# Low part of the last output weight chunk on VectorE, and walks chosen anew with shifts of single steps

## What was changed

One line takes the low part of the last chunk of the output weight (`WO[-1]`) from GpSimd to VectorE. `queue()` adds to the place of each step a shift of that step on that engine alone, from a new table `ENUDGE`, and asserts that steps of one kind keep their order among themselves. The tables `AT`, `NUDGE` and `SHIFT` have new numbers; `NUDGE` grew from about 120 to several hundred entries, and `ENUDGE` is new. The instructions are otherwise the same.

```diff
-    return what == "wo" and not DVE_LO[0] <= WOJ[kb, c] < DVE_LO[1]
+    return what == "wo" and not DVE_LO[0] <= WOJ[kb, c] < DVE_LO[1] and (kb, c) != WO[-1]
...
-        return t + SHIFT.get(f"{engine} {GROUP.get(kind, kind)}", 0.0), i
-
-    return [PLAN[i] for i in sorted(range(len(PLAN)), key=place)]
+        return t + SHIFT.get(f"{engine} {GROUP.get(kind, kind)}", 0.0) + ENUDGE.get((engine,) + s, 0.0), i
+
+    steps = sorted(range(len(PLAN)), key=place)
+    behind = {}
+    for i in steps:
+        kind = "chunk" if PLAN[i][0] == "wolo" and engine == "DVE" else PLAN[i][0]
+        kind = GROUP.get(kind, kind)
+        assert behind.get(kind, -1) < i
+        behind[kind] = i
+    return [PLAN[i] for i in steps]
...
-AT = {"p0": 1.179, "kv1": -0.085, "kv1b": 0.005, "bl": -0.086, "rw0": 8.464, "xk": 0.868, "x1": 0.141, "x1k": 10.987,
...
+AT = {"p0": 0.956, "kv1": -0.085, "kv1b": 0.005, "bl": 0.982, "rw0": 7.987, "xk": 0.847, "x1": 0.17, "x1k": 11.053,
...
+ENUDGE = {("ACT", "chunk", "kv", 0, 0): -3.525, ("ACT", "chunk", "kv", 0, 1): -1.894,
...
+          ("POOL", "rs", 2): -0.63, ("POOL", "wolo", 2, 0): 0.099, ("POOL", "wolo", 4, 1): -0.052,
...
+          ("SP", "load", "wo", 5, 1): -0.043, ("SP", "load", "wo", 7, 0): 0.354, ("SP", "rowload", 0): -2.83,
...
-SHIFT = {"SP load": -0.267, "SP bias": -0.282, "SP rowload": 0.314, "POOL wolo": 0.648, "POOL norm": 0.045,
...
+SHIFT = {"SP load": 0.15, "SP bias": -0.554, "SP rowload": 0.382, "POOL wolo": 0.584, "POOL norm": 0.049,
```

More of the change, by code:

```diff
@@ L120 @@
-NUDGE = {("chunk", "kv", 0, 2): -0.864, ("chunk", "kv", 0, 3): -1.04, ("chunk", "kv", 1, 0): -0.362,
[7 rows of a table removed]
[L128 to L154, removed]
@@ L156 @@
-SHIFT = {"SP load": -0.267, "SP bias": -0.282, "SP rowload": 0.314, "POOL wolo": 0.648, "POOL norm": 0.045,
-         "POOL bias": 0.238, "POOL weigh": 0.251, "POOL gather": 0.417, "POOL mixhi": 0.086, "ACT rows": 0.095,
-         "ACT chunk": -0.002, "ACT norm": 0.007, "ACT vev": -0.016, "ACT turn": 0.003, "ACT soft": 0.082,
-         "ACT vsplit": -0.116, "ACT gather": 0.036, "ACT mixhi": 0.241, "DVE chunk": -0.001, "DVE norm": -0.005,
-         "DVE turn": 0.0, "DVE soft": -0.114, "DVE recip": -0.119, "DVE weigh": 0.103, "DVE vsplit": 0.048,
-         "DVE gfin": -0.041, "DVE gather": 0.029, "DVE mixhi": 0.184, "DVE vev": -0.017}
+AT = {"p0": 0.956, "kv1": -0.085, "kv1b": 0.005, "bl": 0.982, "rw0": 7.987, "xk": 0.847, "x1": 0.17, "x1k": 11.053,
+      "n0": 1.402, "nk": 1.103, "nl": -1.422, "nlk": 2.467, "lead": 1.999, "k1": 0.44, "kvev": 2.66, "knorm": 0.006,
+      "kturn_stick": 4.853, "kturn": 3.783, "qg": 4.33, "qgw": 3.609, "kvw": 3.05, "qev": -5.024, "qturn": 2.811,
+      "first": -4.304, "first_2": 1.398, "span": 1.543, "span_2": 1.355, "span_3": 1.042, "span_4": 0.547,
+      "lag": -1.315, "half": -2.14, "values": 0.479, "recip": -6.019, "weigh": -7.336, "vsplit": -6.654,
+      "gfin": 4.493, "gturn": -0.323, "gather": -0.337, "mixhi": -4.669, "first_5": 0.688, "span_5": 0.375,
[14 rows of a table added]
+      "kvev_4": 0.909, "qturn_1": 0.051, "kvev_last": 0.855, "kturn_last": 0.616, "knorm_last": 0.193,
+      "knorm_3": -0.008, "qg_1": 1.139, "half_5": 0.104, "kvw_3": 2.361, "gturn_1": 1.423, "weigh_1": 0.142,
+      "weigh_0": 0.174, "knorm_5": 0.01, "rsl": 0.727, "k1b": 0.225, "wox": 0.041, "woxk": 0.248, "wok": 0.554,
+      "wokk": -1.028, "wog": -6.333, "wogk": -0.404, "wov": -0.321, "wovk": 0.253, "wor": 0.135, "work": 0.281,
+      "wolo_x": -7.427, "wolo_k": -6.255, "wolo_g": -1.646, "wolo_v": -1.977, "wolo_r": 3.688, "wo0": -0.094,
+      "wo": 0.161, "wo_late": 3.719, "wo_last": 3.119, "vals": 0.488, "vstep": 0.233, "vev": 0.095, "first_4": 0.813,
+      "qg_2": 1.074, "kscale": 0.316, "vev_1": 1.153, "softplus": 1.206, "fsum": 0.765, "fturn": 0.777, "qgs": 0.959,
+      "qgs_3": 0.503, "qgs_4": 0.28, "qgs_5": 0.309, "qscale": 0.87, "woe": 0.952, "woek": 0.33, "q0": 0.12,
+      "q0s": 0.125, "q0w": 0.327}
@@ new lines @@
+NUDGE = {("bias", 12): 0.03, ("bias", 15): 0.124, ("bias", 16): -0.174, ("bias", 17): -0.148, ("bias", 18): 0.109,
+         ("bias", 19): 0.312, ("chunk", "kv", 0, 0): -1.366, ("chunk", "kv", 0, 1): -0.799,
[26 rows of a table added]
+         ("gather", 0): -0.154, ("gather", 10): -0.062, ("gather", 11): 0.179, ("gather", 5): -0.173,
+         ("gfin", 10): 0.073, ("gfin", 11): -0.22, ("gfin", 3): 0.014, ("gfin", 6): -0.029, ("gfin", 7): 0.011,
+         ("gturn", 10): -0.259, ("gturn", 7): -0.064, ("gturn", 8): -0.035, ("gturn", 9): -0.028,
+         ("knorm", 2, 0): 0.03, ("knorm", 2, 1): 0.03, ("knorm", 2, 3): 0.078, ("knorm", 2, 4): 0.034,
+         ("knorm", 2, 5): 0.03, ("knorm", 2, 6): 0.03, ("knorm", 2, 7): 0.027, ("knorm", 3, 2): 0.076,
+         ("knorm", 4, 3): 0.022, ("knorm", 5, 3): -0.011, ("knorm", 5, 4): 0.129, ("knorm", 5, 6): 0.114,
+         ("kscale", 5, 4): 0.101, ("kscale", 5, 7): -0.146, ("kturn", 0, 0): 0.21, ("kturn", 0, 1): 0.339,
+         ("kturn", 0, 2): 0.269, ("kturn", 0, 3): 0.389, ("kturn", 0, 4): 0.177, ("kturn", 0, 5): 0.297,
+         ("kturn", 0, 6): 0.093, ("kturn", 1, 0): 0.424, ("kturn", 1, 1): 0.17, ("kturn", 1, 2): 0.356,
+         ("kturn", 1, 3): 0.067, ("kturn", 1, 4): 0.17, ("kturn", 1, 5): 0.17, ("kturn", 1, 7): 0.17,
+         ("kturn", 2, 1): -0.031, ("kturn", 2, 3): -0.053, ("kturn", 3, 6): 0.449, ("kturn", 4, 5): -0.096,
+         ("kturn", 4, 6): -0.259, ("kturn", 5, 7): -0.011, ("kvev", 0, 0): -0.933, ("kvev", 0, 1): -0.666,
+         ("kvev", 0, 2): 0.132, ("kvev", 0, 3): 0.362, ("kvev", 0, 4): 0.417, ("kvev", 0, 5): 1.582,
+         ("kvev", 0, 6): 1.798, ("kvev", 0, 7): -0.024, ("kvev", 1, 0): -0.02, ("kvev", 1, 1): -0.01,
+         ("kvev", 1, 2): -0.01, ("kvev", 1, 3): -0.01, ("kvev", 1, 4): -0.01, ("kvev", 1, 5): 0.024,
+         ("kvev", 1, 6): -0.01, ("kvev", 2, 0): -0.013, ("kvev", 2, 1): -0.031, ("kvev", 2, 2): -0.076,
+         ("kvev", 2, 3): -0.031, ("kvev", 2, 4): 0.04, ("kvev", 2, 5): 0.179, ("kvev", 2, 6): -0.032,
+         ("kvev", 3, 0): -0.048, ("kvev", 3, 1): -0.291, ("kvev", 3, 7): -0.155, ("kvev", 5, 3): -0.002,
+         ("kvev", 5, 6): -0.004, ("load", "kv", 0, 7): -0.391, ("load", "kv", 1, 2): 0.049,
[13 rows of a table added]
+         ("load", "wo", 9, 1): -0.117, ("mixhi", 1): -0.541, ("mixhi", 10): -0.512, ("mixhi", 11): -0.465,
+         ("mixhi", 7): 0.328, ("proj", 0, 0, 0): -4.043, ("proj", 0, 0, 1): -0.384, ("proj", 0, 0, 2): -0.032,
+         ("proj", 0, 0, 3): 0.035, ("proj", 0, 0, 4): -0.477, ("proj", 0, 0, 5): 0.035, ("proj", 0, 0, 6): -0.02,
+         ("proj", 0, 0, 7): -0.497, ("proj", 0, 1, 0): -0.797, ("proj", 0, 1, 1): -0.331, ("proj", 0, 1, 3): 0.035,
+         ("proj", 0, 1, 5): 0.035, ("proj", 0, 1, 6): 0.035, ("proj", 0, 1, 7): -0.238, ("proj", 0, 2, 0): -0.759,
+         ("proj", 0, 2, 1): 0.56, ("proj", 0, 2, 2): -0.002, ("proj", 0, 2, 3): 0.035, ("proj", 0, 2, 5): 0.035,
+         ("proj", 0, 3, 0): 0.015, ("proj", 0, 3, 1): 0.6, ("proj", 0, 3, 2): 0.211, ("proj", 0, 3, 3): 0.526,
+         ("proj", 0, 3, 5): 0.764, ("proj", 0, 3, 6): 0.035, ("proj", 0, 3, 7): 0.079, ("proj", 0, 4, 1): -0.356,
+         ("proj", 0, 4, 2): 0.035, ("proj", 0, 4, 3): 0.035, ("proj", 0, 4, 5): 0.035, ("proj", 0, 4, 6): -0.035,
+         ("proj", 0, 4, 7): 0.677, ("proj", 0, 5, 0): 0.056, ("proj", 0, 5, 2): 0.035, ("proj", 0, 5, 3): 0.059,
+         ("proj", 0, 5, 5): 0.04, ("proj", 0, 5, 6): -0.002, ("proj", 0, 5, 7): 0.764, ("proj", 0, 6, 0): 0.648,
+         ("proj", 0, 6, 1): 1.054, ("proj", 0, 6, 2): 0.612, ("proj", 0, 6, 3): 0.242, ("proj", 0, 6, 4): 0.043,
+         ("proj", 0, 6, 5): 0.035, ("proj", 0, 6, 6): 0.061, ("proj", 0, 6, 7): 1.082, ("proj", 0, 7, 0): 0.135,
+         ("proj", 0, 7, 1): 0.427, ("proj", 0, 7, 2): 0.343, ("proj", 0, 7, 3): 0.316, ("proj", 0, 7, 4): 0.371,
+         ("proj", 0, 7, 5): 0.298, ("proj", 0, 7, 6): 0.236, ("proj", 0, 7, 7): 0.136, ("proj", 1, 0, 0): 0.078,
+         ("proj", 1, 0, 1): 0.039, ("proj", 1, 0, 4): -0.01, ("proj", 1, 0, 5): 0.07, ("proj", 1, 0, 6): 0.058,
+         ("proj", 1, 0, 7): 0.205, ("proj", 1, 1, 0): 0.091, ("proj", 1, 1, 1): 0.033, ("proj", 1, 1, 3): -0.045,
+         ("proj", 1, 1, 7): -0.025, ("proj", 1, 2, 2): 0.108, ("proj", 1, 2, 3): 0.048, ("proj", 1, 2, 7): 0.221,
+         ("proj", 1, 3, 0): -0.182, ("proj", 1, 3, 1): -0.043, ("proj", 1, 3, 5): -0.01, ("proj", 1, 4, 5): -0.012,
+         ("proj", 1, 5, 4): -0.009, ("proj", 1, 5, 6): -0.055, ("proj", 1, 5, 7): 0.204, ("proj", 1, 6, 0): 0.014,
+         ("proj", 1, 6, 1): -0.043, ("proj", 1, 6, 4): -0.012, ("proj", 1, 7, 0): -0.012, ("proj", 1, 7, 1): -0.046,
+         ("proj", 2, 0, 0): 0.026, ("proj", 2, 1, 0): 0.038, ("proj", 2, 1, 1): 0.056, ("proj", 2, 1, 2): -0.067,
+         ("proj", 2, 1, 7): -0.117, ("proj", 2, 2, 2): -0.082, ("proj", 2, 2, 6): -0.013, ("proj", 2, 2, 7): 0.008,
+         ("proj", 2, 3, 0): 0.007, ("proj", 2, 3, 1): -0.094, ("proj", 2, 3, 5): 0.007, ("proj", 2, 3, 6): -0.072,
```

(65 more changed lines are left out.)

52 lines of the change are left out of this document (42 added, 10 removed), and 94 rows, old and new, of tables (AT, ENUDGE, NUDGE).

## The computation

```python
h = rmsnorm(x, norm_g)
proj = jnp.einsum('bsd,dp->bsp', h, w_in)
...
o_sb = stick_breaking_attention(split_heads(q_sb), split_heads(k_sb), split_heads(v_sb))
o_ch = chunked_relpos_attention(rmsnorm(split_heads(q_ch), q_norm_ch),
                                rmsnorm(split_heads(k_ch), k_norm_ch),
                                split_heads(v_ch), rel_bias)
o_fx = forgetting_attention(rmsnorm(split_heads(q_fx), q_norm_fox),
                            rmsnorm(split_heads(k_fx), k_norm_fox),
                            split_heads(v_fx), log_f.transpose(0, 2, 1))
mixed = jnp.concatenate([merge_heads(o_sb) * jax.nn.silu(g_sb),
                         merge_heads(o_ch) * jax.nn.silu(g_ch),
                         merge_heads(o_fx) * jax.nn.silu(g_fx)], axis=-1)
return x + jnp.einsum('bsm,md->bsd', mixed, w_out)
```

## Where the time went without the edit

| what | before |
|---|---|
| time, median of 3 runs | 379.2 us (378.12 to 381.01) |
| the profiled execution: its time, and its span on the slowest core | 377.95 us, 375.8 us |
| spans of the 8 cores | 373.4 to 375.8 us |
| TensorE, matmuls, busy | 366.0 us (97%), 2102 instructions |
| VectorE busy | 252.8 us (67%) |
| ScalarE busy | 258.9 us (69%) |
| GpSimd busy | 119.2 us (32%) |
| granted TensorE clock, mean of each core | 0.998 to 1.000 |
| DMA | 48.19 MB, mean 128 GB/s |

### One profiled run, no edit

One profiled execution on the slowest core, in us unless ns is written; L12 is line 12 of the kernel. 1 busy time (PEld: TensorE's weight loads), 2 busy tenths in 40 slices (PEclk: granted clock), 3 DMA queues, 4 the chain that ended last, 5 costly groups with the idle time before them and its releaser, 6 DMA issues.

```text
span 375.8 us, 6153 instructions; the slowest of 8 cores (373.4 to 375.8 us)
## 1 busy us (share of the span) xinstructions
PE 366.0 (97%) x2102; PEld 312.7 (83%) x2102; DVE 252.8 (67%) x486; ACT 258.9 (69%) x514; POOL 119.2 (32%) x154
## 2 busy tenths in 40 slices
...
GB/s 167 259 274 252 281 248 218 126 28 30 30 29 35 145 44 12 167 54 29 28 203 200 102 112 56 58 78 258 161 64 141 106 252 134 120 71 114 188 197 57
DMA packets 23902, 48.19 MB, mean 128 GB/s; under 512 B 2672, under 2 KB 3264, under 8 KB 23872
## 3 DMA queue, kind: packets, MB, share of 16 engines
...
q0 software_dynamic: 32, 0.01, 0.1%
HBM read 47.23 MB, written 0.56 MB: 127 GB/s over the span
## 4 chain that ended last, share of the span: by engine, by line
PE 84%; ACT 4%; DMA 4%; DVE 4%; issue 1%; POOL 0%; POOLq 0%; SPq 0%; ACTq 0%; DVEq 0%
PE ps L1411 48%; PE ps L1458 8%; PE ps L1429 6%; PE ps L1499 5%; PE ps L1523 5%; PE ps L1507 5%; DMA rawkv<-xT 3%; PE ps L1544 3%; PE ps L1471 2%; PE ps L1443 2%; DMA rawkv<-band_bias 1%; ACT wkv L969 1%; PE ps L1478 1%; ACT kst L1051 1%; DVE wkv L1163 1%
## 5 line engine op out<-in xcount | busy, mean ns | idle before, releaser
L1411 PE MATMUL ps<-wkv,xs 128*128 128x512 f32 (+2 forms) x1002 | 226.2, 365 | 2.4 <-DVE wkv L1163 1.1
L1411 PEld LDWEIGHTS ps<-wkv,xs 128*128 128x128 f32 x1002 | 167.1, 188 | 31.1 <-DVE wkv L1163 2.1
L869 POOL TENSOR_TENSOR kmr<-kms,mhalf 128x4 f32<-128x4 f32 x26 | 27.7, 1064 | 58.2 <-DVE kms L1178 58.2
L1163 DVE TENSOR_TENSOR wqg<-wraw,wqg 128x512 fp32r<-128x512 f32 x48 | 36.4, 760 | 9.0 <-ACT wqg L969 8.0
L1458 PE MATMUL ps<-wqg,xs 128*128 128x512 f32 x144 | 41.8, 401 | 0.0
L1288 DVE TENSOR_TENSOR pt<-ps,pt 128x512 fp32r<-128x512 f32 (+1 forms) x42 | 26.8, 641 | 19.6 <-ACT pt L1107 19.1
L1107 ACT ACTIVATE pt<-ps 128x512 fp32r<-128x512 f32 (+1 forms) x42 | 23.3, 559 | 22.1 <-PE ps L1507 22.1
L1210 DVE SCALAR_TENSOR_TENSOR kst<-ps,cst,kst 64x256 fp32r<-64x256 f32 x52 | 25.1, 483 | 18.4 <-ACT kst L1053 17.4
L1163 DVE TENSOR_TENSOR wkv<-wraw,wkv 128x512 fp32r<-128x512 f32 (+1 forms) x51 | 35.1, 718 | 2.6 <-ACT wkv L969 2.4
L969 ACT ACTIVATE wqg<-wraw 128x512 fp32r<-128x512 f32 x52 | 32.4, 628 | 4.2 <-PE ps L1458 3.9
L907 POOL TENSOR_TENSOR z<-z,rb 128x1024 f32<-128x1024 f32 x8 | 17.1, 2138 | 53.7 <-DVE rb L1282 53.7
...
## 6 DMA issues: line engine op xcount, KB each, us to landing
...
```

The source lines that it names most:

```text
L869: nc.gpsimd.tensor_tensor(kmr[:, i % 4, :], kms[:, :], mhalf[:, 0:HU], ALU.pow).then_inc(s_kmr, 1)
L1163: nc.vector.tensor_tensor(lo, shaped(chunk_raw(c), lo), hi.bitcast(F32), ALU.subtract).then_inc(s_wlo, 1)
L1411: ins = nc.tensor.matmul(ps[:, at, 0:w0], xk, wkv[:, k, w, 0:w0], **flags)
```

## Timing with the edit

Run time went up by 1.5%.

The new kernel is slower: 384.62 us median (384.17 to 385.61, 4 runs) against 378.69 us (378.12 to 381.01, 4 runs), a ratio of 1.0148 with a 95% interval of 1.0100 to 1.0197, or 5.9 us. The profiled execution took 384.17 us, with a span of 382.1 us on its slowest core, core 6; the cores spanned 380.2 to 382.1 us, so all eight became slower, by 4 to 8 us each.

What follows compares the result with a forecast made beforehand. TensorE was taken to bound the kernel, its matmuls busy 366.0 of 375.8 us. Savings of 0.3 + 0.2 + 0.9 + 0.3 = 1.7 us off 379.2 gave 377.5 us, range 375.2 to 379.9 us.

Steps and rivals of the forecast that it cites:

- 3.9 us is the most that a better order can return: Whole kernel: TensorE's waits on other engines, 1.1, 0.8, 0.8 and 1.2 us, were taken as the most to win.
- a step late by 0.5 us at four or five places: Short, chained waits of several engines: new walks fit worse, giving 381 us; slower by over 1% had chance 0.05.
- 0.3 us of the waits for x: First 20 us, first blocks of x: 0.3 us of TensorE's 1.2 us of waits was to go.
- Half of the waits of 1.1 and 0.8 us in the middle: Middle: TensorE's waits for a low weight part (1.1 us) and a turned probability (0.8 us) lose some 0.9 us.
- The last two low parts are made side by side: Kernel's end: GpSimd and VectorE make the last two chunks' low parts at the same time, winning 0.3 us.
- the second wait of 0.28 us: Kernel's end: TensorE's wait for the last chunk's low part was to go, 0.3 us.
- the term for VectorE: Kernel's end: VectorE's subtraction for the last chunk was to take 0.7 to 0.8 us; GpSimd took 1.26 us each.
- The first wait: Kernel's end: TensorE's 0.53 us wait for the second-last chunk's low part goes if ScalarE's high copy comes earlier; 0.2 counted.

## Afterwards

### Why the prediction was wrong

The prediction was 377.5 us, 0.4% faster, with 5% for slower by over 1%. The kernel took 384.62 us, slower by 1.48% (1.00 to 1.97%).

**The main cause is the order of work in the first 20 us.** With the new order of this stage put into the old kernel, and nothing else, it took 383.54 us, 1.0126 times before (1.0090 to 1.0161), of the 1.0148 of the whole change. Two of its cores had a slow stretch twice as long as the rest, but the mean of all cores' spans rose by 5.1 us as well. In the changed kernel TensorE was 4.3 us further behind when it had done its first 20 us of work, of 5.9 us at the end. The tables load the first half of x's second row group ahead of the second half of its first. TensorE needs the latter for the fourth block of its walk, and it idled 2.6 to 3.7 us for it on every core. After that its granted clock stood at 1.2 GHz, half, until some 1.7 us of full speed were gone. With that idle time filled by multiplications of zeros the clock stayed full on all cores and two undisturbed executions took 382.89 and 383.31 us against 384.62, and the mean span of the cores fell by 1.2 us: the clock alone is 1.2 us, counted in matmuls done by 20 us, to 1.7 us, counted as missing clock. The difference of the two was not taken apart. By the Trainium skill, "TensorE: Matmul & The Clock Gate", section "Terms", a slow clock costs its time times the share of missing pulses. The 1.70 us that windows of 1 us of the slowest core sum up to is that product.

The order of x is not all of the stage. Put back alone in the new kernel it returned 1.6 us of the 4.3 us that are lost when TensorE has done its first 20 us of work, put alone into the old one it cost 2.1 us there, and 1.4 us of the time (1.0037, 1.0010 to 1.0063). TensorE's own walk, which takes up the second row group for two blocks before the first is finished, is 1.1 us more at that point. The whole stage put back returned 4.0 us there, which leaves 1.3 us for the other engines' walks; putting the low part of the second weight chunk ahead of the second row group's second half on VectorE only moved the wait to that half, and what that order is worth once TensorE's walk is also put back was not run.

Point by point:

- *New walks can only take away TensorE's idle time, or add some, and 3.9 us is the most that a better order can return.* True, but the loss was sized by the same list, and that step failed. The prediction used the waits before as the bound of the change. They bound the gain alone. For the loss there was no such bound, and the idle times that did not exist before, because the order avoided them, are in no row of the page. The loss was sized as a step late by 0.5 us at four or five places, 2.0 to 2.5 us in sum and 381 us, with a chance of 0.05 for more than 1%. Measured were one wait of 2.6 to 3.7 us and the clock that it cost.
- *0.3 us of the waits for x will go, since in the first 20 us the DMA is the limit and a walk cannot make the data land sooner.* This step failed in sign. The DMA was the limit (share 0.96 before, 0.97 after), but just for that reason the order in which halves are asked for decides which is there first: a walk cannot bring all data sooner, and it can bring the needed half later. The term was forecast as 0.3 us won; the stage lost 4.3 us. The numbers were in the full diff of the tables: the time of the step x (0,1), the second half of the first row group, became -2.794 (0.17 - 2.964), that of x (1,0), the first half of the second, became -9.590 (0.847 - 10.437), where before they were -0.476 and -0.233. The order had turned.
- *Half of the waits of 1.1 and 0.8 us in the middle will go, 0.9 us.* The 1.1 us went, and a wait of 1.4 us for a query chunk's low part came near 59 us, the same on all cores; on the slowest core the 0.8 us became 0.4, with 0.5 us and, near 363 us, 0.7 us beside it, where 0.3 us stood before. In sum nothing was won. Behind the first 60 us of work the new walks lost 1.5 us more than the old ones.
- *The last two low parts are made side by side, and the second wait of 0.28 us goes.* Right in TensorE's rows, wrong in the term for VectorE: 0.7 to 0.8 us was assumed, and the subtraction took 1.36 us. The assumed figure is the page's mean, 760 ns, which mixes chunks made alone with chunks made beside GpSimd. With this move alone in the old kernel the time was 1.0024 times before (0.9992 to 1.0056), so it has no measurable part in the loss or in any gain. *The first wait, of which 0.2 of 0.5 us was counted*: in the changed kernel it is gone; with the move alone it stayed, 0.54 us.

The losses do not add. With the old first stage put back into the new kernel, 4.0 us were regained after TensorE's first 20 us of work, and 2.0 us at the end: the undisturbed cores averaged 378.85 us against 380.9. The next stage then waited 2.6 us for query chunks and not 1.4 us. Its new order was late as well, and the late first stage had hidden that. The cause of those waits was not taken apart.
